# First attention: the mix of the two softmax halves moves from VectorE to GpSimd, with turns and values one step later

**Profile.** The page is one execution under the profiler, slowest core; times in us unless marked ns, Lnnn a source line. Parts: engine busy times, 40 slices in busy tenths (PEclk is TensorE's granted clock), DMA queues, the critical chain, the costliest instruction groups (busy, mean ns, idle before and its releaser), DMA issues.

```text
span 2754.2 us, 34234 instructions
## 1 busy us (share of the span) xinstructions
PE 2546.2 (92%) x14407; PEld 1724.0 (63%) x14407; DVE 1018.1 (37%) x1689; ACT 774.9 (28%) x1219; POOL 687.2 (25%) x208
## 2 busy tenths in 40 slices
PE   8999989889999998888988889989998999999999
PEld 7867777777888542332323333337676778888887
DVE  4368766755322301011011110112458472360332
ACT  6566634534222010000100000032543232411211
POOL 3412645626542000000000000024132024344443
PEclk9999989889999999999999999999998899999999
DMA  5232202112227799999999999983120022432232
GB/s 168 92 55 96 70 21 92 62 48 92 92 92 274 291 417 427 427 428 428 427 428 428 427 428 428 427 328 122 51 84 5 17 77 92 141 104 92 92 100 84
DMA packets 131485, 554.52 MB, mean 201 GB/s; under 512 B 7256, under 2 KB 88608, under 8 KB 104864
## 3 DMA queue, kind: packets, MB, share of 16 engines
q1 hardware_dynamic: 131360, 552.72, 51.7%
HBM read 542.18 MB, written 10.52 MB: 201 GB/s over the span
## 4 chain that ended last, share of the span: by engine, by line
PE 71%; DMA 13%; DVE 8%; ACT 4%; issue 2%; POOL 2%; SPq 0%; DVEq 0%; ACTq 0%
DMA S<-in_w_up 12%; PE PS L2245 8%; PE PS L614 7%; PE PS L2212 7%; PE PS L616 7%; PE PS L615 7%; PE PS L2195 2%; PE PS L3611 2%; PE PS L3613 2%; PE PS L3614 2%; PE PS L2256 1%; PE PS L2714 1%; DMA S<-in_w_down 1%; PE PS L623 1%; PE PS L625 1%
## 5 line engine op out<-in xcount | busy, mean ns | idle before, releaser
L2212 PE MATMUL PS<-S 128*64 128x512 f32 x2032 | 453.8, 596 | 73.1 <-DMA S<-in_w_up 69.3
L614 PE MATMUL PS<-r_block,r_block 128*128 128x512 f32 x1008 | 397.8, 395 | 12.7 <-POOL r_block L2589 4.4
L2589 POOL TENSOR_TENSOR r_block<-S,r_block 128x2048 fp32r<-128x2048 f32 (+1 forms) x63 | 277.7, 4410 | 505.8 <-ACT r_block L2577 460.6
L615 PE MATMUL PS<-r_block,r_block 128*128 128x512 f32 x1008 | 393.1, 390 | 0.0
L616 PE MATMUL PS<-r_block,r_block 128*128 128x512 f32 x976 | 381.0, 390 | 0.0
L2212 PEld LDWEIGHTS PS<-S 128*64 128x64 f32 x2032 | 139.8, 137 | 378.6 <-issue 246.1
L489 POOL TENSOR_TENSOR r_block<-S,r_block 128x2048 fp32r<-128x2048 f32 x48 | 222.9, 4644 | 339.5 <-ACT r_block L481 236.0
L2441 POOL TENSOR_TENSOR S<-S 128x1024 f32<-128x1024 f32 x4 | 9.5, 2397 | 976.9 <-DVE S L2429 976.9
L2245 PE MATMUL PS<-S 128*64 128x512 f32 x1024 | 225.6, 597 | 6.0 <-DMA S<-in_w_down 2.7
L614 PEld LDWEIGHTS PS<-r_block,r_block 128*128 128x128 f32 x1008 | 189.7, 188 | 56.7 <-issue 7.0
L2577 ACT ACTIVATE r_block<-S 128x2048 fp32r<-128x2048 f32 (+1 forms) x65 | 117.8, 1812 | 350.1 <-PE PS L616 160.3
(11 more groups left out here) (516 smaller groups left out, 4046.4 us busy)
## 6 DMA issues: line engine op xcount, KB each, us to landing
S<-in_w_up SPq DMA_DIRECT2D x64, 2048.0 KB, 21.1
S<-in_w_down SPq DMA_DIRECT2D x64, 2048.0 KB, 25.7
S<-in_w_gate SPq DMA_DIRECT2D x63, 2048.0 KB, 18.0
S<-in_w_in SPq DMA_DIRECT2D x57, 1024.0 KB, 5.3
S<-in_w_up SPq DMA_DIRECT2D x16, 1024.0 KB, 5.4
S<-in_w_down SPq DMA_DIRECT2D x16, 1024.0 KB, 4.9
S<-decay_rows SPq DMA_DIRECT2D x8, 1024.0 KB, 6.8
S<-in_w_out SPq DMA_DIRECT2D x8, 1024.0 KB, 5.2
```

Of the source, the lines that this page charges most:

```text
L614: pe.matmul(out, wh, r32(HT[:, dc, :]), start=(dc == 0), stop=False)
L615: pe.matmul(out, wh, r32(low[:, dc, :]), start=False, stop=False)
L2212: mm = pe.matmul(PS[c * CAP:(c + 1) * CAP, 2 + 2 * m + g, :], XE[:, 2 * q + r, e * CAP:(e + 1) * CAP], w[:, r, 1024 * g + 512 * c:1024 * g ...
L2589: pool.tensor_tensor(r32(w), w, rounded(high2(name)), ALU.subtract).then_inc(sem("w2_low"), 1)
```

**Timings so far.**

| what | us |
|---|---|
| time, median of 3 (lowest to highest) | 2757.3 (2750.64 to 2760.07) |
| profiled execution: its own time | 2756.01 |
| profiled execution: span | 2754.2 |
| first and last start of a scores matmul (L716) | 154.7, 237.9 |
| scores of steps four apart, starts | 199.60, 210.34 |
| the last step's scores, start | 237.38 |
| the last `output` (L941), start | 245.14 |
| one reciprocal (L929), one coefficient (L931) | 0.15, 0.22 |
| one exponential (L825), one copy of `pT` (L833) | 0.68, 0.60 |

**Computes.**

```python
def block(qblk):
    sc = jnp.einsum('bqhtd,bkhtd->bhtqk', qblk, k).astype(jnp.float32) * scale
    pr = jax.nn.softmax(sc, axis=-1)
    pd = pr[:, :, 0] - lam * pr[:, :, 1]
    return jnp.einsum('bhqk,bkhe->bqhe', pd.astype(v.dtype), v)
# behind it: oa = rmsnorm(oa, subln_w[l]) * (1.0 - lambda_init)
```

**Modification.** GpSimd makes `pd` in two passes over 512 columns: the product of the second half with the coefficient, then the sum with the first half. VectorE keeps the maxima, the reciprocal and the coefficient. The exponentials have three places instead of two. Turns stand three steps behind the scores and values four. In VectorE's step the order is now maximum, coefficient of the step before, output; `output` of a head stands in step 8 + 4h instead of 7 + 4h. GpSimd's squares stand between its mixes.

```diff
--- before.py
+++ after.py
@@ -229,7 +229,7 @@
     "at_negmax 32, gd_erows1 32, ro_round 9",
     "at_rcp 32, ro_top 8, iv_asm3 10",
     "at_coef 32, ro_mask 3, iv_diag3 6",
-    "at_pd 32, ro_slot 1, iv_rows3 8",
+    "at_pd 64, ro_slot 1, iv_rows3 8",
     "at_o 8, ro_pos 2, iv_low3 5",
     "ot_low 2, t_cs 8",
     "an_scaled 8, t_bonus 4",
@@ -643,7 +643,7 @@
         A0 = M_DYN + 20480
         qk_turned = at(A0 + 3072, 2, T)
         qk_tmp = at(A0 + 1024, 2, T)
-        pr = at(A0 + 2048, 2, 2, T)
+        pr = [at(A0 + o, 2, T) for o in (2048, 3072, 7168)]
         pd = at(A0 + 4096, 2, T)
         pT = at(A0 + 5120, 2, T)
         nmx = at(A0 + 6152, 4, 2)
@@ -718,7 +718,7 @@
                 mm.then_inc(sem("at_scores"), 1)
 
             def turn(i):
-                pe.wait_ge(*count("at_pd", i + 1))
+                pe.wait_ge(*count("at_pd", 2 * (i + 1)))
                 if i:
                     pe.wait_ge(*count("at_pt", i))
                 for kc in range(TC):
@@ -737,17 +737,17 @@
                                    V[:, kc, h * P:(h + 1) * P], start=(kc == 0), stop=(kc == TC - 1))
                 mm.then_inc(sem("at_pv"), 1)
 
-            for s in range(A_STEPS + 3):
+            for s in range(A_STEPS + 4):
                 if s < A_STEPS:
                     scores(s)
                 if s == 1:
                     pe.wait_ge(*count("ab_gc", 1))
                     pe.transpose(PS[0:64, 7, 0:P], GC.rearrange("p d c h -> p (d c h)"), ident)\
                         .then_inc(sem("ab_turned"), 1)
-                if 2 <= s <= A_STEPS + 1:
-                    turn(s - 2)
-                if s >= 3:
-                    values(s - 3)
+                if 3 <= s <= A_STEPS + 2:
+                    turn(s - 3)
+                if s >= 4:
+                    values(s - 4)
             pe.wait_ge(*count("at_exp", 2 * A_STEPS))
 
         def heads_out_pe(pe):
@@ -764,12 +764,28 @@
                 for j in range(n):
                     split_pool(pool, (kind, j))
             split_pool(pool, ("g", 0, 0))
-            for h in range(AH):
+
+            def mix(i):
+                pool.wait_ge(*count("at_coef", i + 1))
+                if i >= 2:
+                    pool.wait_ge(*count("at_turned", i - 1))
+                pool.tensor_tensor(pd[:, i % 2, :], pr[i % 3][:, 1, :], coef[:, i:i + 1].to_broadcast([P, T]), ALU.mult)\
+                    .then_inc(sem("at_pd"), 1)
+                pool.wait_ge(*count("at_pd", 2 * i + 1))
+                pool.tensor_tensor(pd[:, i % 2, :], pd[:, i % 2, :], pr[i % 3][:, 0, :], ALU.add).then_inc(sem("at_pd"), 1)
+
+            def squares(h):
                 pool.wait_ge(*count("at_o", h + 1))
                 if h >= 2:
                     pool.wait_ge(*count("an_ss", h - 1))
                 o = OA[:, :, h * P:(h + 1) * P]
                 pool.tensor_tensor(osq[h % 2], o, o, ALU.mult).then_inc(sem("an_sq"), 1)
+
+            for i in range(A_STEPS):
+                mix(i)
+                if i >= 7 and (i - 7) % TC == 0:
+                    squares((i - 7) // TC)
+            squares(AH - 1)
             pool.wait_ge(*count("an_scaled", AH))
             split_pool(pool, ("g", 0, 1))
 
@@ -819,10 +835,10 @@
 
             def exps(i):
                 act.wait_ge(*count("at_negmax", i + 1))
-                if i >= 2:
-                    act.wait_ge(*count("at_pd", i - 1))
+                if i >= 3:
+                    act.wait_ge(*count("at_pd", 2 * (i - 2)))
                 for t in range(2):
-                    act.activation(pr[:, i % 2, t, :], PS[:, 2 * (i % 3) + t, :], ACT.Exp,
+                    act.activation(pr[i % 3][:, t, :], PS[:, 2 * (i % 3) + t, :], ACT.Exp,
                                    bias=nmx[:, i % 4, t:t + 1],
                                    accum_out=sums[:, i, t:t + 1]).then_inc(sem("at_exp"), 1)
 
@@ -838,8 +854,8 @@
                 if s == 1:
                     act.wait_ge(*count("ab_turned", 1))
                     act.activation(GCT[0:64, :], PS[0:64, 7, 0:P], ACT.Copy).then_inc(sem("ab_rows"), 1)
-                if 1 <= s <= A_STEPS:
-                    copy_turned(s - 1)
+                if 2 <= s <= A_STEPS + 1:
+                    copy_turned(s - 2)
             act.activation(warm, eps, ACT.Sqrt).then_inc(sem("an_ln"), 1)
             act.wait_ge(*count("an_ss", AH))
             act.activation(oln, oss, ACT.Sqrt, bias=eps, scale=1.0 / P).then_inc(sem("an_ln"), 1)
@@ -924,17 +940,12 @@
                 dve.wait_ge(*count("at_scores", i + 1))
                 dve.tensor_reduce(nmx[:, i % 4, :], PS[:, b:b + 2, :], AX.X, ALU.max, negate=True).then_inc(sem("at_negmax"), 1)
 
-            def mix(i):
+            def coefficient(i):
                 dve.wait_ge(*count("at_exp", 2 * (i + 1)))
                 dve.reciprocal(rcp[:, i, :], sums[:, i, :]).then_inc(sem("at_rcp"), 1)
                 dve.wait_ge(*count("at_rcp", i + 1))
-                dve.scalar_tensor_tensor(coef[:, i:i + 1], sums[:, i, 0:1], nlam, rcp[:, i, 1:2],
-                                         ALU.mult, ALU.mult).then_inc(sem("at_coef"), 1)
-                dve.wait_ge(*count("at_coef", i + 1))
-                if i >= 2:
-                    dve.wait_ge(*count("at_turned", i - 1))
-                dve.scalar_tensor_tensor(pd[:, i % 2, :], pr[:, i % 2, 1, :], coef[:, i:i + 1], pr[:, i % 2, 0, :],
-                                         ALU.mult, ALU.add).then_inc(sem("at_pd"), 1)
+                dve.tensor_scalar(coef[:, i:i + 1], sums[:, i, 0:1], nlam, rcp[:, i, 1:2],
+                                  ALU.mult, ALU.mult).then_inc(sem("at_coef"), 1)
 
             def output(h):
                 dve.wait_ge(*count("at_pv", TC * (h + 1)))
@@ -946,15 +957,15 @@
                 dve.wait_ge(*count("an_sq", h + 1))
                 dve.tensor_reduce(oss[:, :, h], osq[h % 2], AX.X, ALU.add).then_inc(sem("an_ss"), 1)
 
-            for s in range(A_STEPS + 2):
-                if s >= 2:
-                    mix(s - 2)
-                if s >= 7 and (s - 7) % TC == 0:
-                    output((s - 7) // TC)
+            for s in range(A_STEPS + 3):
                 if s < A_STEPS:
                     maxima(s)
-                if s >= 9 and (s - 9) % TC == 0:
-                    sum_squares((s - 9) // TC)
+                if 1 <= s <= A_STEPS:
+                    coefficient(s - 1)
+                if s >= 8 and (s - 8) % TC == 0:
+                    output((s - 8) // TC)
+                if s >= 10 and (s - 10) % TC == 0:
+                    sum_squares((s - 10) // TC)
             output(AH - 1)
             sum_squares(AH - 1)
             dve.wait_ge(*count("an_ln", 2))
```

**Outcome.** Change in run time: +0.53%.

| | before | changed |
|---|---|---|
| time, median of 19 runs each (lowest to highest) | 2756.25 us (2746.69 to 2765.79) | 2770.08 us (2764.56 to 2775.57) |
| span of the profiled execution | 2754.2 us | 2769.8 us |
| scores of the first step, start | 154.7 us | 155.3 us |
| scores of the last step, start | 237.4 us | 254.9 us |
| last output operation, start | 245.1 us | 265.1 us |

The changed kernel takes 1.0053 times as long, with a 95% interval of 1.0042 to 1.0065. By this ratio it takes 14.6 us more, between 11.6 and 17.9 (the two medians differ by 13.8). The attention alone, from the first scores to the last output, went from 90.4 to 109.8 us.

The account below looks back on a forecast made before the run. It took TensorE (2.56 us a step) and VectorE (2.69) as nearly level in attention. Steps -3.4, six stalls +12.0, start about -2.5 and end +2.5 gave +8.6 us: 2765.5 us, range 2758 to 2773.

Parts of the forecast that it names:

- three chances: Whole kernel: faster by over 0.3% 0.07, within 0.3% 0.47, slower by over 0.3% 0.46.
- The wait: output behind the maximum and the coefficient leaves TensorE idle about 2.0 us at each new head.: Attention, new heads: values wait for the later output, TensorE idle about 2.0 us; six stalls before the last scores, +12.0 us.
- The other way out: Attention: TensorE's queue is behind enough to hide the stall, leaving about 2752 us; no chance of its own given.
- Four steps then cost 12.2 us, 10.2 of work and 2.0 of wait.: Attention, each group of four steps: 12.2 us with the stall at a new head, instead of 10.74.
- The step without waits falls from 2.69 to 2.56 us, as VectorE loses the mix.: Attention steps: TensorE's 2.56 us sets the pace, GpSimd at about 2.4; 26 steps save 0.13 each, -3.4 us.
- The deeper start saves 2.5 us.: Start of the attention: first steps no longer wait for VectorE's mix, about -2.5 us.
- The end costs 2.5 us more.: Last scores to last output: last stall, one more step and 1.4 us of longer mix, +2.5 us.
- Nothing behind takes it back.: After the attention: TensorE goes into projections and the layers behind move as one, so the +8.6 us stays.

Follow-up runs that it names:

- the kernel with filler: Changed kernel, output still late, TensorE running the next step's score matmuls twice over before waiting at a new head; ratio 1.0035 to the kernel before, median 2767.08 us.

**Why the prediction was right, and what it missed.**

The main cause of the measured outcome: VectorE's output of a head was put behind the maximum and the coefficient of its step, and TensorE, in order, can't write the next head's values before it. The wait costs 2.0 us at each new head, behind six of the seven waits the granted clock is 0.51 to 0.60 for 3.5 us, and four steps take 13.8 us instead of 10.74. With output alone moved back ahead of the maximum, and all else of the change kept, the kernel took 0.9999 times the time of before (0.9981 to 1.0018) and the attention 89.5 us instead of 109.8. With output alone moved late in the kernel before, and the mix left on VectorE, the time rose by 12.1 us (ratio 1.0044, 1.0024 to 1.0063), though the clock stayed at 1.00.

The prediction added up a rise of 8.6 us and said 2765.5 us, 2758 to 2773; measured were 2770.08 us, a rise of 14.6 (11.6 to 17.9). The direction, the range and the cause held, and of its three chances the one for slower by over 0.3% (0.46) came true, just behind the likeliest. That the total came so near is in part luck: over the attention, the only stretch that it forecast, the last output came 20.0 us later and not 8.6.

- *The wait: output behind the maximum and the coefficient leaves TensorE idle about 2.0 us at each new head.* Right: values start at 205.81 us where the turn would have let them start at 203.84. The other way out, that the wait hides because TensorE is behind, did not happen; every one of the seven shows, with 12.6 us of idle time in all.
- *Four steps then cost 12.2 us, 10.2 of work and 2.0 of wait.* This is the step that failed. It took the work behind the wait at the full clock and put what follows the wait at nothing. The row of four scores is 1.13 us ahead of the wait and 2.00 behind it, the granted clock is 0.51 from 206.9 to 210.4 us, and the group costs 13.8. The step behind the wait takes 4.17 us where others take 2.54. Where TensorE was given throwaway matmuls during the same wait, the clock stayed at 1.00 and the group cost 12.27. The missing 1.6 us come six times before the last scores: 9.8 us (six times 1.63). TensorE's page of the Trainium skill ("TensorE: Matmul & The Clock Gate", Part 1) says that the low level of 1.2 GHz is the default and activity releases it; the trace agrees on both levels (0.51 and 1.00 of 2.4 GHz). Not every wait is followed by it: the six had 1.81 us of idle time each, the seventh 1.72, and the clock stayed at 1.00 behind it; waits with 1.43 us of idle time, made in the kernel before by the same late output, left it at 1.00 too.
- *The step without waits falls from 2.69 to 2.56 us, as VectorE loses the mix.* Right in the changed kernel, whose steps between two heads start 2.54 us apart (199.75, 202.29). But with the waits gone, GpSimd binds: its sum takes 1.27 us, not the 1.04 of the square that the forecast was made from, and four steps take 10.4 us. Its two passes and a quarter of a square are 2.57 us a step, not 2.4, and so not under TensorE's 2.54. The gain to be had was 0.35 us in four steps, not 0.5.
- *The deeper start saves 2.5 us.* Wrong by about 2: the scores of the sixth step start at 167.02 us instead of 167.45 (counted from the first scores, 1.0 us sooner). The first turns wait 1.84 us for GpSimd, and the scores behind them run at the low clock too (2.08 us).
- *The end costs 2.5 us more.* Right: from last scores to last output 10.2 us instead of 7.8. The seventh wait lies here, and behind it the clock did not fall.
- *Nothing behind takes it back.* Not contradicted, and not settled to the last us. The terms as measured make 20.0 us (18.0 between sixth and last scores, -0.4 before, 2.4 behind): the forecast 8.6, the low clock 9.8, the start 2.1, less 0.5 for the rest. The two profiles of the changed kernel agree on the attention; the times rose by 14.6 in one series and by 20.7 (13.8 to 27.5) in another. Behind the attention one and the same program varied by 8 us between two executions. Whether the change gives some us back there on average stays open, and so does where the 5 us between 20.0 and 14.6 go.

**What to carry to other kernels.**

When a pipeline's order is rewritten, look up for each buffer with a single place who frees it, and where that release stands in its engine's order: an operation of 0.7 us that was moved behind three others (maximum, reciprocal, coefficient) cost 3 us a head, more than the freed engine could give. Price a wait of an engine whose clock depends on its activity with what follows it: here a wait of 2.0 us cost 3.6, because the clock fell behind it. And moving work to an idle engine pays only down to that engine's own step, 10.4 us of four steps against 10.74 in this case.

**What the runs showed of the hardware.**

- At each of six heads, in two profiles, 1.81 us of idle time of TensorE were followed by a granted clock of 0.51 to 0.60 over 3.5 us, mostly the 1.2 GHz level. Idle time of 1.43 us (six heads of the kernel before with output late) was followed by 1.00 each time. About 1.7 us went both ways: 1.00 behind the last wait of the changed kernel (1.72, two profiles), 0.62 behind the last wait of the kernel with filler (1.71). The work around these waits differs too, so the length alone is not shown to decide. Throwaway matmuls in the gap kept the clock at 1.00.
- GpSimd's product with a broadcast operand takes 1.04 us for 128x512 (1036 to 1042 ns), its sum of two full operands 1.27 (1260 to 1274 ns).
- A VectorE operation with two operands in SBUF, one element a partition, took 1.03 us instead of 0.22 when it started 20 ns behind a GpSimd operation, and ended with it. The page "SBUF — State Buffer" of the Trainium skill ("Who interferes with whom") states that the second input of such an instruction comes through a read interface that it shares with GpSimd, and calls the shared ports an exclusive lock; this row agrees. The changed kernel writes the same coefficient as an operation with scalar operands, and there it took 272 to 275 ns each time, also with GpSimd busy beside it (at 204.80 us, during a sum that started at 203.73).
